# Summing the squares of the prompt's attention outputs with two float32r products on split squares

## The chip, the cores and the metric

The kernel runs on one core of a Trainium2 chip. The metric is the device time of one execution in microseconds; a lower time is better. The kernel before takes 1189.85 us (median of three runs, 1189.44 to 1191.15 us). Its profiled execution is a run of its own, with a time of its own (below).

## The reference

One inference step of a one-layer streaming encoder: 512 prompt tokens and 16 meta tokens of one stream, and 16 new tokens for each of 8 running streams (128 sample tokens). A large input projection feeds a gated short convolution and a differential attention with 8 heads; both branches are merged, normalised, and sent through a mixture of 32 experts. The change touches only the normalisation of each head's attention output, the last lines of this function:

```python
def diff_attention(q, k, v, q_chunk, k_chunk, lam, lam_init, subln_g):
    s = jnp.einsum('bqhmd,bkhmd->bhmqk', q, k).astype(jnp.float32) * (D_QK ** -0.5)
    ...
    o = jnp.einsum('bhqk,bkhd->bqhd', a.astype(v.dtype), v).astype(jnp.float32)
    o = o * lax.rsqrt(jnp.mean(o * o, axis=-1, keepdims=True) + RMS_EPS) * subln_g * (1.0 - lam_init)
    return o.astype(v.dtype)
```

Here `o` has 128 values (D_V) for each head and token, and its mean square is over these 128 values. All data are float32.

## The kernel before

The program has two parts. The first (`project_and_attend`) projects, attends and applies the two branch matrices; the second routes, runs the experts and combines. A barrier of all engines stands between them.

Precision is kept by splitting: a float32 operand becomes a rounded float32r part (`w_hi`, `x_hi`) and the remainder (`w_lo`, `x_lo`), and a product is three float32r matmuls (hi*hi, hi*lo, lo*hi). Of each pair ScalarE writes the hi part with a copy, and VectorE the lo part with a subtraction. Transposes, scores, values and the sum of squares are plain float32 matmuls instead; the trace shows each of these as two matmul records.

The first part runs eight heads. `turns` calls `body(i, units, attend)` with i = 0 (projections only), i = 1 to 7 (projections of head i and attention of head i-1, called here "turn i"), and i = 8 ("the last turn": attention of the last head, with no projections left). Each turn has eight steps, u = 0 to 7. In turns 1 to 7 a step is a `unit`: one projection (h, cg, bg, gc, ga, k, v, q) of 48 float32r matmuls, in two halves with a PSUM bank each, followed by a piece of the attention. In the last turn there are no units, and the products of the conv branch with its matrix, `branch_product(0, u)`, take their place; they are also 48 matmuls each. After the last turn, `second_branch` does the same for the attention branch, eight products.

No scheduler orders the work: each engine has its own program in program order, written out by `body` of that engine, and semaphores join them. Within one engine nothing passes an instruction that waits.

The sum of squares of turn i goes as follows. At u = 6 PE computes the attention output of 512 prompt tokens into `bank_o`, transposed: 128 values of the head on the partitions, tokens along the row (`prompt_values`). ScalarE copies it to `ya` and squares it into `square` (`take_output`, L638 and L639), and goes on to copy the rows of k (`take_rows`, L647 to L650). At u = 7, after the projection of q, PE multiplies `square` with a matrix of ones (`sum_squares`): L487 for the 128 sample tokens and L488 for the 512 prompt tokens, so that every partition holds the sum. ScalarE takes the square root (`take_roots`, L665 and L666) and then copies the rows of v, again L647 to L650. Much later VectorE takes the reciprocal and scales `ya` (`norm`, L921 and L924). In the last turn this is done at once (`norm_and_evict`, L951 to L957), in two halves, with the eviction of the last conv product between them.

PE's next work after `sum_squares` is: in turns 1 to 7 the transposes of v's rows (`turn_rows`, L477 to L481), then the next projection, and after nine of its matmuls `turn_cache` (L390), which waits for ScalarE to have taken v's rows out of `bank_t`. In the last turn it is `branch_product(0, 7)` (L361 to L363).

VectorE's program at u = 7 is: the lo part of the next weights, `split(i + 1, 0)` (L771), which waits for ScalarE's hi part (L548), and at the end `lay_out_q` (L965). ScalarE's L548 waits until PE has done with the product before the current one, since the buffer for weights is in two halves. In the last turn the step u = 6 of VectorE ends with the evictions of product 6 (L943) and the lo parts of two normalised heads, `split_head(4)` and `split_head(5)` (L933).

Of the kernel before, what the change touches and what calls it, by code (L numbers as in the profile page):

```python
# [24 lines left out]
F32 = mybir.dt.float32  # L25
F32R = mybir.dt.float32r
U32 = mybir.dt.uint32
I32 = mybir.dt.int32
ALU = mybir.AluOpType
ACT = mybir.ActivationFunctionType  # L30
AX = mybir.AxisListType

P = 128
D = 1024
KT = D // P
META, SEQ, STREAMS, NEW, PAST = 16, 512, 8, 16, 256
SAMPLE = STREAMS * NEW
T = META + SEQ + SAMPLE
TOK = SEQ + SAMPLE
# [20 lines left out]
NU = len(UNITS)  # L60
# [36 lines left out]
def slab(nc, ctx, name, floats):  # L97


    base = (nc.sbuf_base + 31) // 32 * 32  # L100
    ctx.enter_context(nc.sbuf_tensor(name, [P, floats], F32))
    return lambda name, shape, dt, at: nc.alloc_sbuf_tensor_at(name, shape, dt, offset=base + 4 * at)


def project_and_attend(nc, d, keep):

    with ExitStack() as ctx:
        sb = lambda name, shape, dt=F32: ctx.enter_context(nc.sbuf_tensor(name, shape, dt))
# [37 lines left out]
        state_rows = mixT[0:20, 0:2, :].rearrange("p a b -> p (a b)")  # L146
        last_rows = mixT[0:18, 0:2, :].rearrange("p a b -> p (a b)")
        gated = kT[:, 0:TOK]
        square, root, ones, eps, gain = sb("square", [P, TOK]), sb("root", [P, TOK]), sb("ones", [P, P]), sb("eps", [P, 1]), sb("gain", [P, 2])

        bank_u = [pb("bank_u0", [P, 512]), pb("bank_u1", [P, 512])]
        bank_s = [pb("bank_s0", [P, 1024]), pb("bank_s1", [P, 1024])]
        bank_t, bank_o = pb("bank_t", [P, 512]), pb("bank_o", [P, 512])
# [8 lines left out]
                 "k_cache_in", "v_cache_in", "t_full", "t_free", "o_full", "o_free", "r_full", "r_free",  # L162
                 "max_ready0", "max_ready1", "exp_done0", "exp_done1", "scores0", "scores1", "mix_ready",
                 "q_maps_ready", "kv_stored", "last_stored", "last_turned", "rows_copied",
                 "yc_hi_done", "yc_lo_done", "ya_hi_done", "ya_lo_done", "normed", "gate_ready", "merged_done", "merged_hi", "mix_meta_lo", "mix_meta_copied", "v_meta_done"]
        s = {n: sem("a_" + n) for n in names}
        x_in = [sem(f"a_x_in{b}") for b in range(TB)]
        w_in_sem = [sem("a_w_in0"), sem("a_w_in1")]
# [11 lines left out]
        fill_o = lambda i, n: 7 * i - 7 + n  # L180
# [3 lines left out]
        O_TURN, O_ROWS, O_SAMPLE, O_PROMPT, O_NORM = 2, 3, 4, 5, 6  # L184
# [98 lines left out]
        def _(pe):  # L283
# [199 lines left out]
            def sum_squares(i):  # L483


                pe.wait_ge(s["o_free"], fill_o(i, O_NORM) + 1)
                pe.matmul(bank_n, ones[:], square[:, SEQ:TOK], start=True, stop=True)  # L487
                pe.matmul(bank_o[:], ones[:], square[:, 0:SEQ], start=True, stop=True).then_inc(s["o_full"], 1)  # L488

            def turn_last():  # L490

# [49 lines left out]
        def _(act):  # L541
# [94 lines left out]
            def take_output(i, n, first, w):  # L636
                act.wait_ge(s["o_full"], fill_o(i, n) + 1)
                act.copy(ya[:, bass.ds(i - 1, 1), first:first + w].rearrange("p a t -> p (a t)"), bank_o[:, 0:w])  # L638
                act.activation(square[:, first:first + w], bank_o[:, 0:w], ACT.Square).then_inc(s["o_free"], 1)  # L639

            def take_rows(i, n):
# [125 lines left out]
        def _(v):  # L767
            def split(i, u, pair=None):
                n = NU * i + u if pair is None else 2 * pair + u
                v.wait_ge(s["split_hi"], n + 1)  # L770
                v.tensor_tensor(w_lo[:, u % 2], w_raw[:, u % 2], w_hi[:, u % 2].bitcast(F32), ALU.subtract).then_inc(s["split_lo"], 1)  # L771
# [10 lines left out]
                                ALU.subtract).then_inc(s["meta_lo"], 1)  # L782

            v.memset(ones[:], 1.0).then_inc(s["ones_ready"], 1)
            v.memset(eps[:], EPS)
            v.memset(q_maps[:], 0.0)
            v.drain()
# [52 lines left out]
            def evict_bg(i):  # L840
                n = NU * i + 2
                for half in range(2):
                    w = TOK // 2
                    v.wait_ge(s["half_done"], 2 * n + half + 1)
                    v.tensor_tensor(yc[:, bass.ds(i, 1), w * half:w * (half + 1)].rearrange("p a t -> p (a t)"),
                                    bank_u[half][:, 0:w], conv[:, w * half:w * (half + 1)], ALU.mult).then_inc(evicted[half], 1)

            def take_cache_last(i):
                for f in range(0, 5, 2):
                    v.wait_ge(s["t_full"], fill_t(i, f // 2) + 1)  # L850
                    w = P * min(4, 17 - 4 * f)
                    v.tensor_copy(kcT[:, 4 * P * f:4 * P * f + w], bank_t[:, 0:w]).then_inc(s["t_free"], 1)
# [73 lines left out]
            def split_conv():  # L926
                for k in range(KT):
                    v.wait_ge(s["yc_hi_done"], k + 1)
                    v.tensor_tensor(x_lo[:, k, 0:TOK], yc[:, k], x_hi[:, k, 0:TOK].bitcast(F32), ALU.subtract).then_inc(s["yc_lo_done"], 1)

            def split_head(k):
                v.wait_ge(s["ya_hi_done"], k + 1)
                v.tensor_tensor(ya_lo[:, k], ya[:, k], ya_hi[:, k].bitcast(F32), ALU.subtract).then_inc(s["ya_lo_done"], 1)  # L933
# [34 lines left out]
            def body(i, units, attend):  # L968
                for u in range(NU):
                    if not units and u == 0:  # L970
                        take_cache_last(i)
                    if u + 1 < NU:
                        split(i, u + 1)
                    else:
                        split(i + 1, 0)
                    if units and UNITS[u] == "cg":
                        if not attend:
                            v.wait_ge(s["hist_done"], 1)
                        evict_cg(i)
                    if units and not attend and u == 3:  # L980
                        prepare()
                    if units and UNITS[u] == "bg":
                        evict_bg(i)
                    if not units and u == NU - 1:
                        norm_and_evict(i)
                    elif not units and u > 0:
                        evict_branch(0, u, u % 2)
                    if attend:
                        if u == 0:
                            if units:  # L990
                                take_cache(i)
                            else:
                                split_conv()
                            maximum(i, 0, 4 * P)
                            if not units:
                                evict_branch(0, 0, 0)
                            scale_rows(i)
                            take_v_meta(i - 1)
                        if u == 1:
                            take_probT(i)  # L1000
                        if u == 2:
                            take_rows(i)
                        if 2 <= u <= 5:
                            take_turned(i, u - 2)
                        if 1 <= u <= 4:
                            maximum(i, u, keys(u - 1))
                            combine_maps(i, u - 1)
                    if not units:
                        for k in {3: (0,), 4: (1,), 5: (2, 3), 6: (4, 5), 7: (6,)}.get(u, ()):
                            split_head(k)  # L1010
                    if attend and u == 5 and not (isinstance(i, int) and i == 1):
                        norm(i - 1)
                if units:
                    lay_out_q(i)
# [905 lines left out]
```

## Time and profile before

| | |
|---|---|
| median of three runs | 1189.85 us |
| profiled execution, its own time | 1190.43 us |
| span of that execution | 1188.60 us |
| PE busy | 1149.0 us, 97% of the span |
| DVE (VectorE) busy | 740.2 us, 62% |
| ACT (ScalarE) busy | 596.6 us, 50% |
| mean granted TensorE clock | 0.985 |

Times inside the trace are microseconds from the start of the span. A matmul row shows a start and a duration; matmuls are pipelined, so that the next one starts before the duration of the last has passed, and the distance between two starts is what one costs. PEld is the weight load. A bracket at the end of a row is the time for which the engine sat idle before it, and the instruction that ended this. In the profile DVE is VectorE, ACT ScalarE, PE TensorE.

### The profile page before, as it was taken

The page shows a single profiled execution, that of the slowest core. Times are in us where ns is not written, and L with a number is a line of the kernel's source. Part 1 is how long each engine was busy: PE and PEld are TensorE (multiplying, and loading weights), DVE is VectorE, ACT ScalarE, POOL GpSimd, SP SyncE. Part 2 cuts the span into 40 slices and gives each one's busy share as a digit, 9 for nine tenths or more (in the row PEclk, how much of TensorE's full clock was granted, in tenths as well). Part 3 has the DMA queues.
Part 4 walks back from the last instruction along what each step waited for, and adds up shares of the span by engine and source line. Part 5 has one row for each costly group of instructions (what it writes and reads, how often), then busy time and mean ns, then how long its engine had stood idle before and what let it go on. Part 6 is the DMA issues. An engine that isn't in the chain of part 4 may idle for free. (4 is left out here: it accounts for less than half of the span.)

```text
span 1188.6 us, 20227 instructions
## 1 busy us (share of the span) xinstructions
PE 1149.0 (97%) x7088; PEld 1020.2 (86%) x7088; DVE 740.2 (62%) x1351; ACT 596.6 (50%) x1006; POOL 87.1 (7%) x91
## 2 busy tenths in 40 slices
PE   9999999999999999999989999898799999999997
PEld 8999999899999999999979899687688888878862
DVE  3326355365453654546555754557898999889945
ACT  3233344434344344343375632303688888888952
POOL 0000000000000000000000000011222222222113
PEclk9999999999999999999999999898799999999999
DMA  6623415225253152521533343823699999999917
GB/s 202 169 77 110 115 57 162 83 76 138 64 150 91 46 160 76 150 76 53 162 87 101 87 115 104 305 92 128 245 364 358 355 352 367 377 373 373 367 54 266
DMA packets 178475, 210.50 MB, mean 177 GB/s; under 512 B 14054, under 2 KB 141543, under 8 KB 178428
## 3 DMA queue, kind: packets, MB, share of 16 engines
q1 hardware_dynamic: 155440, 188.07, 47.8%
q10 hardware_dynamic: 13644, 10.77, 2.9%
q0 software_dynamic: 9344, 11.03, 2.7%
q8 instruction: 28, 0.46, 0.2%
q14 instruction: 19, 0.16, 0.0%
HBM read 200.19 MB, written 32.71 MB: 196 GB/s over the span
## 5 line engine op out<-in xcount | busy, mean ns | idle before, releaser
L345 PE MATMUL bank_u<-x_hi,w_hi 128*128 128x320 f32 (+1 forms) x1024 | 327.0, 319 | 0.4 <-DVE x_lo L776 0.4
L346 PE MATMUL bank_u<-x_lo,w_hi 128*128 128x320 f32 (+1 forms) x1024 | 319.2, 312 | 0.0
L347 PE MATMUL bank_u<-x_hi,w_lo 128*128 128x320 f32 (+1 forms) x1024 | 318.4, 311 | 0.0
L345 PEld LDWEIGHTS bank_u<-x_hi,w_hi 128*128 128x128 f32 x1024 | 192.7, 188 | 8.6 <-issue 7.0
L346 PEld LDWEIGHTS bank_u<-x_lo,w_hi 128*128 128x128 f32 x1024 | 193.1, 189 | 0.0
L347 PEld LDWEIGHTS bank_u<-x_hi,w_lo 128*128 128x128 f32 x1024 | 193.1, 189 | 0.0
L771 DVE TENSOR_TENSOR w_lo<-w_raw,w_hi 128x1024 fp32r<-128x1024 f32 x80 | 97.7, 1221 | 114.6 <-ACT w_hi L548 113.9
L548 ACT CAST w_hi<-w_raw 128x1024 fp32r<-128x1024 f32 x80 | 83.4, 1043 | 45.6 <-issue 28.4
L1514 PE MATMUL banks<-w_hi_space,xT_hi 128*128 128x512 f32 x256 | 103.6, 405 | 1.1 <-issue 1.1
L1516 PE MATMUL banks<-w_hi_space,xT_lo 128*128 128x512 f32 x256 | 100.6, 393 | 0.0
L1515 PE MATMUL banks<-w_lo_space,xT_hi 128*128 128x512 f32 x256 | 100.6, 393 | 0.0
L627 ACT ACTIVATE prob<-bank_s,neg_max 128x512 f32<-128x512 f32 (+4 forms) x80 | 45.7, 571 | 88.0 <-DVE neg_max L872 87.9
L1628 DVE TENSOR_TENSOR w_lo_space<-second_up,w_hi_space 128x1024 fp32r<-128x1024 f32 x64 | 75.5, 1219 | 5.3 <-ACT w_hi_space L1575 5.0
L1628 DVE TENSOR_TENSOR w_lo_space<-first_up,w_hi_space 128x1024 fp32r<-128x1024 f32 x61 | 71.9, 1218 | 7.2 <-ACT w_hi_space L1575 7.0
L1575 ACT CAST w_hi_space<-second_up 128x1024 fp32r<-128x1024 f32 x64 | 64.4, 1058 | 10.3 <-DMA second_up<-in_w_gate_up 5.5
L1236 POOL TENSOR_SCALAR of_block<-const_sb,picks,choice_id 128x32 f32<-128x32 f32 x16 | 7.5, 484 | 800.5 <-DVE picks L1310 800.5
L1575 ACT CAST w_hi_space<-first_up 128x1024 fp32r<-128x1024 f32 x60 | 60.2, 1059 | 10.4 <-DMA first_up<-in_w_gate_up 6.9
L1514 PEld LDWEIGHTS banks<-w_hi_space,xT_hi 128*128 128x128 f32 x256 | 48.7, 190 | 12.0 <-issue 2.4
L1516 PEld LDWEIGHTS banks<-w_hi_space,xT_lo 128*128 128x128 f32 x256 | 48.5, 189 | 10.4
L1515 PEld LDWEIGHTS banks<-w_lo_space,xT_hi 128*128 128x128 f32 x256 | 48.7, 190 | 9.1
L1535 PE MATMUL banks<-w_hi_space,aT_hi 128*128 128x512 f32 x128 | 50.0, 390 | 1.6 <-DVE aT_lo L1652 1.6
L1537 PE MATMUL banks<-w_hi_space,aT_lo 128*128 128x512 f32 x128 | 50.1, 391 | 0.0
(288 smaller groups left out, 2162.8 us busy)
## 6 DMA issues: line engine op xcount, KB each, us to landing
w_raw<-in_w_in SPq DMA_DIRECT2D x64, 512.0 KB, 4.1
first_up<-in_w_gate_up SPq DMA_DIRECT2D x16, 2048.0 KB, 12.1
second_up<-in_w_gate_up SPq DMA_DIRECT2D x16, 2048.0 KB, 12.0
first_down<-in_w_down SPq DMA_DIRECT2D x16, 1024.0 KB, 10.9
second_down<-in_w_down SPq DMA_DIRECT2D x16, 1024.0 KB, 11.0
k_cache<-in_cache_k SPq DMA_DIRECT2D x16, 512.0 KB
v_cache<-in_cache_v SPq DMA_DIRECT2D x16, 512.0 KB
w_raw<-in_w_branch SPq DMA_DIRECT2D x16, 512.0 KB, 4.4
```

The source lines that it names most:

```text
L345: pe.matmul(out, w_hi[:, u % 2, k, :], x_hi[:, k, cols], start=(k == 0), stop=False)
L346: pe.matmul(out, w_hi[:, u % 2, k, :], x_lo[:, k, cols], start=False, stop=False)
L347: last = pe.matmul(out, w_lo[:, u % 2, k, :], x_hi[:, k, cols], start=False, stop=(k == KT - 1))
L548: act.copy(w_hi[:, u % 2], w_raw[:, u % 2]).then_inc(s["split_hi"], 1)
L771: v.tensor_tensor(w_lo[:, u % 2], w_raw[:, u % 2], w_hi[:, u % 2].bitcast(F32), ALU.subtract).then_inc(s["split_lo"], 1)
L1514: pe.matmul(bank_g[par][:], xT_hi[:, par, k, :], up_hi[:, k, :], start=(k == 0), stop=False)
L1515: pe.matmul(bank_g[par][:], xT_hi[:, par, k, :], up_lo[:, k, :], start=False, stop=False)
L1516: last = pe.matmul(bank_g[par][:], xT_lo[:, par, k, :], up_hi[:, k, :], start=False, stop=(k == KT - 1))
L1535: pe.matmul(bank_d[:, cols], aT_hi[:, k, :], down_hi[:, par, k, cols], start=(k == 0), stop=False)
L1537: last = pe.matmul(bank_d[:, cols], aT_lo[:, k, :], down_hi[:, par, k, cols], start=False, stop=(k == 1))
L1575: act.copy(up_hi[:, 2 * x:2 * x + 2, :], up_raw[par][:, 2 * x:2 * x + 2, :]).then_inc(up_hi_done, 1)
L1628: v.tensor_tensor(up_lo[:, s, :], up_raw[par][:, s, :], up_hi[:, s, :].bitcast(F32), ALU.subtract).then_inc(up_lo_done, 1)
```

## The change

For the 512 prompt tokens, the one float32 product `ones x square` is replaced by two float32r products that add up in the same bank: `ones_r x square_hi` and `ones_r x square_lo`. ScalarE writes `square_hi` with a second Square of the same bank (the output type rounds it), ahead of the old one. VectorE subtracts it from `square` and writes the remainder `square_lo` over `square`, at step u = 7 behind `split(i + 1, 0)`; a new semaphore `square_split` tells PE, which waits for it between the two products. The ones in float32r are made once at the start. The 128 sample tokens stay as they were. The new buffers are `square_hi` and `ones_r`; `square` and `square_lo` share a place.

```diff
--- before.py
+++ after.py
@@ -146,7 +146,10 @@
         state_rows = mixT[0:20, 0:2, :].rearrange("p a b -> p (a b)")
         last_rows = mixT[0:18, 0:2, :].rearrange("p a b -> p (a b)")
         gated = kT[:, 0:TOK]
-        square, root, ones, eps, gain = sb("square", [P, TOK]), sb("root", [P, TOK]), sb("ones", [P, P]), sb("eps", [P, 1]), sb("gain", [P, 2])
+        square_place = slab(nc, ctx, "square_slab", TOK)
+        square, square_lo = square_place("square", [P, TOK], F32, 0), square_place("square_lo", [P, SEQ], F32R, 0)
+        square_hi, ones_r = sb("square_hi", [P, SEQ], F32R), sb("ones_r", [P, P], F32R)
+        root, ones, eps, gain = sb("root", [P, TOK]), sb("ones", [P, P]), sb("eps", [P, 1]), sb("gain", [P, 2])
 
         bank_u = [pb("bank_u0", [P, 512]), pb("bank_u1", [P, 512])]
         bank_s = [pb("bank_s0", [P, 1024]), pb("bank_s1", [P, 1024])]
@@ -162,7 +165,7 @@
                  "k_cache_in", "v_cache_in", "t_full", "t_free", "o_full", "o_free", "r_full", "r_free",
                  "max_ready0", "max_ready1", "exp_done0", "exp_done1", "scores0", "scores1", "mix_ready",
                  "q_maps_ready", "kv_stored", "last_stored", "last_turned", "rows_copied",
-                 "yc_hi_done", "yc_lo_done", "ya_hi_done", "ya_lo_done", "normed", "gate_ready", "merged_done", "merged_hi", "mix_meta_lo", "mix_meta_copied", "v_meta_done"]
+                 "yc_hi_done", "yc_lo_done", "ya_hi_done", "ya_lo_done", "normed", "gate_ready", "merged_done", "merged_hi", "mix_meta_lo", "mix_meta_copied", "v_meta_done", "square_split"]
         s = {n: sem("a_" + n) for n in names}
         x_in = [sem(f"a_x_in{b}") for b in range(TB)]
         w_in_sem = [sem("a_w_in0"), sem("a_w_in1")]
@@ -485,7 +488,9 @@
 
                 pe.wait_ge(s["o_free"], fill_o(i, O_NORM) + 1)
                 pe.matmul(bank_n, ones[:], square[:, SEQ:TOK], start=True, stop=True)
-                pe.matmul(bank_o[:], ones[:], square[:, 0:SEQ], start=True, stop=True).then_inc(s["o_full"], 1)
+                pe.matmul(bank_o[:], ones_r[:], square_hi[:], start=True, stop=False)
+                pe.wait_ge(s["square_split"], i)
+                pe.matmul(bank_o[:], ones_r[:], square_lo[:], start=False, stop=True).then_inc(s["o_full"], 1)
 
             def turn_last():
 
@@ -636,6 +641,8 @@
             def take_output(i, n, first, w):
                 act.wait_ge(s["o_full"], fill_o(i, n) + 1)
                 act.copy(ya[:, bass.ds(i - 1, 1), first:first + w].rearrange("p a t -> p (a t)"), bank_o[:, 0:w])
+                if n == O_PROMPT:
+                    act.activation(square_hi[:], bank_o[:], ACT.Square)
                 act.activation(square[:, first:first + w], bank_o[:, 0:w], ACT.Square).then_inc(s["o_free"], 1)
 
             def take_rows(i, n):
@@ -782,6 +789,8 @@
                                 ALU.subtract).then_inc(s["meta_lo"], 1)
 
             v.memset(ones[:], 1.0).then_inc(s["ones_ready"], 1)
+            v.drain()
+            v.tensor_copy(ones_r[:], ones[:])
             v.memset(eps[:], EPS)
             v.memset(q_maps[:], 0.0)
             v.drain()
@@ -927,6 +936,10 @@
                 for k in range(KT):
                     v.wait_ge(s["yc_hi_done"], k + 1)
                     v.tensor_tensor(x_lo[:, k, 0:TOK], yc[:, k], x_hi[:, k, 0:TOK].bitcast(F32), ALU.subtract).then_inc(s["yc_lo_done"], 1)
+
+            def split_square(i):
+                v.wait_ge(s["o_free"], fill_o(i, O_PROMPT) + 2)
+                v.tensor_tensor(square_lo[:], square[:, 0:SEQ], square_hi[:].bitcast(F32), ALU.subtract).then_inc(s["square_split"], 1)
 
             def split_head(k):
                 v.wait_ge(s["ya_hi_done"], k + 1)
@@ -981,6 +994,8 @@
                         prepare()
                     if units and UNITS[u] == "bg":
                         evict_bg(i)
+                    if attend and u == NU - 1:
+                        split_square(i)
                     if not units and u == NU - 1:
                         norm_and_evict(i)
                     elif not units and u > 0:
```

The instructions of PE in the last turn, from the end of `branch_product(0, 6)` to the start of `branch_product(0, 7)`, before and then in the changed kernel, each row with the semaphores that it waits for (`a_` is the prefix of the first part's semaphores):

```order
L361 MATMUL bank_u<-x_hi,w_hi 128x320
L362 MATMUL bank_u<-x_lo,w_hi 128x320
L363 MATMUL bank_u<-x_hi,w_lo 128x320
L487 MATMUL bank_s<-square,ones 128x128 [waits a_o_free]
L488 MATMUL bank_o<-square,ones 128x512
L361 MATMUL bank_u<-x_hi,w_hi 128x320 [waits a_evicted0,a_split_lo]
L362 MATMUL bank_u<-x_lo,w_hi 128x320
```

```order
L364 MATMUL bank_u<-x_hi,w_hi 128x320
L365 MATMUL bank_u<-x_lo,w_hi 128x320
L366 MATMUL bank_u<-x_hi,w_lo 128x320
L490 MATMUL bank_s<-square,ones 128x128 [waits a_o_free]
L491 MATMUL bank_o<-square_hi,ones_r 128x512
L493 MATMUL bank_o<-square_lo,ones_r 128x512 [waits a_square_split]
L364 MATMUL bank_u<-x_hi,w_hi 128x320 [waits a_evicted0,a_split_lo]
L365 MATMUL bank_u<-x_lo,w_hi 128x320
```

L488 has become L491 and L493, and L493 waits for VectorE; the whole next product stands behind it.

The instructions of VectorE (DVE) in the last turn, from the evictions of product 6 to the normalisation of the last head, before and then in the changed kernel:

```order
L943 TENSOR_TENSOR yc<-bank_u,gate 128x320 [waits a_half_done,a_gate_ready]
L943 TENSOR_TENSOR yc<-bank_u,gate 128x320 [waits a_half_done]
L933 TENSOR_TENSOR ya_lo<-ya,ya_hi 128x640 [waits a_ya_hi_done] x2
L771 TENSOR_TENSOR w_lo<-w_raw,w_hi 128x1024 [waits a_split_hi]
L951 RECIPROCAL root<-root 128x320 [waits a_o_free]
L954 TENSOR_TENSOR yc<-bank_u,gate 128x320 [waits a_half_done,a_gate_ready]
```

```order
L956 TENSOR_TENSOR yc<-bank_u,gate 128x320 [waits a_half_done,a_gate_ready]
L956 TENSOR_TENSOR yc<-bank_u,gate 128x320 [waits a_half_done]
L946 TENSOR_TENSOR ya_lo<-ya,ya_hi 128x640 [waits a_ya_hi_done] x2
L778 TENSOR_TENSOR w_lo<-w_raw,w_hi 128x1024 [waits a_split_hi]
L942 TENSOR_TENSOR square_lo<-square,square_hi 128x512 [waits a_o_free]
L964 RECIPROCAL root<-root 128x320 [waits a_o_free]
```

The new subtraction L942 stands behind three lo parts, and ahead of the reciprocal.

## Rows read from the trace of the kernel before

**Rows 1.** Page, part 1: engine, busy us (share of the span) and instructions.
```profile
PE 1149.0 (97%) x7088; PEld 1020.2 (86%) x7088; DVE 740.2 (62%) x1351; ACT 596.6 (50%) x1006; POOL 87.1 (7%) x91
```

**Rows 2.** The line's own view of L488, all eight turns.
```profile
L488 PE MATMUL bank_o<-square,ones x16: 592/594/596, 147.9 to 677.0; 128*128 128x512 f32 x16
```

**Rows 3.** Timeline of PE, turn 1: start, duration, instruction, [idle before].
```profile
147.90 1.02 PE L488 MATMUL bank_o<-square,ones 128*128 128x512 f32 x2
148.76 0.60 PE L477 MATMUL bank_t<-const_sb,vT 128*128 128x128 f32 x4
...
150.62 0.31 PE L347 MATMUL bank_u<-x_hi,w_lo 128*128 128x328 f32 x1
151.09 0.66 PE L390 MATMUL bank_t<-const_sb,k_cache 128*128 128x128 f32 x4 [0.15 <-ACT v_rows L647]
```

**Rows 4.** Timeline of PE in the expert stage, two float32r matmuls of 512 columns.
```profile
892.06 0.39 PE L1516 MATMUL banks<-w_hi_space,xT_lo 128*128 128x512 f32 x1
892.29 0.39 PE L1514 MATMUL banks<-w_hi_space,xT_hi 128*128 128x512 f32 x1
```

**Rows 5.** Timeline of ACT, turn 1, around the squares and around the roots.
```profile
140.66 0.60 ACT L639 ACTIVATE square<-bank_o 128x512 f32<-128x512 f32 x1
...
147.88 0.42 ACT L597 COPY qT<-bank_u 128x320 f32<-128x320 f32 x1 [2.94 <-PE bank_u L347]
148.32 1.28 ACT L665 ACT_TABLE_LOAD   x1
```

**Rows 6.** Waits of PE: line, waited for, us in total, times, longest.
```profile
PE bank_t L390 <- ACT v_rows L647: 1.7, 7, 0.7
```

**Rows 7.** Timeline of DVE, turn 2: the instruction ahead of the new subtraction.
```profile
220.86 1.23 DVE L771 TENSOR_TENSOR w_lo<-w_raw,w_hi 128x1024 fp32r<-128x1024 f32 x1 [6.81 <-ACT w_hi L548]
```

**Rows 8.** Timeline of PE, turn 2: the product whose second half will wait.
```profile
223.70 1.02 PE L488 MATMUL bank_o<-square,ones 128*128 128x512 f32 x2
```

**Rows 9.** Timeline of PE, last turn, end of product 6 to start of product 7.
```profile
676.56 1.02 PE L488 MATMUL bank_o<-square,ones 128*128 128x512 f32 x2
...
677.57 0.31 PE L362 MATMUL bank_u<-x_lo,w_hi 128*128 128x320 f32 x1
677.72 0.31 PE L363 MATMUL bank_u<-x_hi,w_lo 128*128 128x320 f32 x1
```

**Rows 10.** Timeline of DVE, last turn.
```profile
676.54 0.49 DVE L943 TENSOR_TENSOR yc<-bank_u,gate 128x320 f32<-128x320 f32 x1 [1.59 <-PE bank_u L363]
676.95 1.55 DVE L933 TENSOR_TENSOR ya_lo<-ya,ya_hi 128x640 fp32r<-128x640 f32 x2
678.41 1.22 DVE L771 TENSOR_TENSOR w_lo<-w_raw,w_hi 128x1024 fp32r<-128x1024 f32 x1
680.57 2.15 DVE L951 RECIPROCAL root<-root 128x320 f32<-128x320 f32 x1 [0.94 <-ACT root L666]
682.64 0.43 DVE L954 TENSOR_TENSOR yc<-bank_u,gate 128x320 f32<-128x320 f32 x1
...
685.04 0.43 DVE L954 TENSOR_TENSOR yc<-bank_u,gate 128x320 f32<-128x320 f32 x1
```

**Rows 11.** Timeline of ACT, last turn, the root of the 512 prompt tokens.
```profile
679.86 0.68 ACT L666 ACTIVATE root<-bank_o,eps 128x512 f32<-128x512 f32 x1
```

**Rows 12.** Timeline of PE, first product of the second branch.
```profile
684.33 0.31 PE L363 MATMUL bank_u<-x_hi,w_lo 128*128 128x320 f32 x1
684.47 0.31 PE L361 MATMUL bank_u<-ya_hi,w_hi 128*128 128x320 f32 x1
...
685.52 0.42 PE L361 MATMUL bank_u<-ya_hi,w_hi 128*128 128x320 f32 x1 [0.45 <-DVE yc L954]
```

**Rows 13.** Stretches: us, busy (x) of PE, PEld, DVE, ACT, POOL, PEclk, DMA share, GB/s.
```profile
677.00:685.00 8.00, 8.00 (x53) 7.57 (x51) 7.06 (x7) 4.12 (x6) 0.00 (x0) 1.00 0.37 109
...
746.60:753.40 6.80, 5.51 (x13) 4.36 (x14) 4.97 (x5) 4.06 (x4) 0.00 (x0) 0.50 0.96 373
```

**Rows 14.** Timeline of PE, first instruction after the barrier of the two parts.
```profile
747.89 0.79 PE L1126 MATMUL banks<-w_hi_space,x_hi 128*128 128x512 f32 x1 [5.69 <-DVE w_lo_space L1257]
```

## The prediction

> **What bounds the kernel now.** I read first who is busy: PE is, for 97% of the span [rows 1], so an edit counts by what it does to the time at which PE's next instruction can start. Then the line that goes: L488 has 16 records, two for each of 8 products [rows 2]. In turn 1 they start at 147.90 and the next instruction at 148.76 [rows 3], so one product costs PE 0.86 us, 6.9 us in all.
>
> Then what PE waits for soon after. Its whole list of waits has one entry near this place: L390 waits 7 times, 1.7 us together, for ScalarE's copy of v's rows [rows 6]. The reader is to see in [rows 3] that the nine matmuls ahead of it end with one that starts at 150.62, that its successor could start 0.15 later, near 150.8, and that L390 starts at 151.09 behind an idle bracket. So in turns 1 to 7 PE is not the last to arrive here. ScalarE is, and what it did before decides. After the second eviction of q (147.88) it loads a table from 148.32 for 1.28 us, and the roots and the copies of v's rows come behind that [rows 5]. The table load starts while the old product still runs (147.90 + 1.02 = 148.92, [rows 3]). So it does not wait for the product, and the root finds the sum ready when the load ends at 149.60. This chain starts from the end of the q projection and does not hang on how long L488 takes.
>
> Last, the last turn by itself. There, behind L488, PE goes directly into a product of 48 matmuls with no wait: L488 starts at 676.56, the second matmul of the product at 677.57, the third 0.15 later [rows 9]. So the first one streams from 677.42.
>
> **What the change does in turns 1 to 7.** Two float32r matmuls of 512 columns are 0.23 us apart [rows 4]; two of them cost 0.46 instead of 0.86, a gain of 0.40 us on PE per turn, if the second doesn't wait. Does it? The tightest case is turn 2. L771 starts there at 220.86 [rows 7]. ScalarE has one more Square of 512 ahead of it, at most 0.60 us [rows 5], so L771 starts near 221.46 and hands on after 1.23 - 0.08 us. (The 0.08: VectorE starts the next instruction that much before the end of the last, as 676.54 + 0.49 against 676.95 in [rows 10].) The new subtraction, 128x512, is in no row. Nearest are 0.49 us for 320 columns and 1.55 us for two of 640, some 0.82 each since they overlap by 0.08 [rows 10]. These are its bounds; on the line between them 512 columns take 0.69. It ends near 223.3. PE wants it behind the first product, at 223.70 + 0.23 = 223.93 [rows 8]. So it is on time by some 0.6 us, and there is no new wait.
>
> The 0.40 us gained is not kept. L390 waits for ScalarE, whose chain has not moved, so PE arrives 0.40 us sooner and its idle of 0.15 becomes 0.55. Gain of turns 1 to 7: 0. That holds from both sides: even if float32r matmuls behind float32 ones cost up to the 0.43 of half an old product, PE would be no later than before. The extra Square costs nothing either, since ScalarE sits idle for 2.94 us before the second eviction of q [rows 5]. The cover is gone only if it grew by five times. The new subtraction falls into a gap of VectorE, which waits 6.81 us ahead of L771 [rows 7]. The cast of ones at the start stands where VectorE has nothing to do but wait for the first tile; I put it at 0, and unhidden it would be under the 0.49 us of a 320-column instruction [rows 10].
>
> **What it does in the last turn.** Here PE reaches the sum of squares at the end of product 6, with VectorE just as busy. Its program has the eviction of product 6 (676.54), two lo parts of heads (676.95) and L771 (678.41, 1.22 us), without a pause [rows 10]. The new subtraction stands behind all of them. Step by step:
> - it starts at 678.41 + 1.22 - 0.08 = 679.55 and ends, with 0.69, at 680.24;
> - PE starts 0.05 us after VectorE's release (685.04 + 0.43 against 685.52, [rows 10, 12]), at 680.29. Until then it has run only the first half, from 676.56, and stands idle for some 3.3 us;
> - the matmul costs 0.23, and a first matmul after a wait 0.1 more (0.42 long against 0.31, [rows 12]). Product 7 streams from 680.62, where it streamed from 677.42: a delay of 3.20 us.
>
> The 0.40 that this turn's product saves is in that number already. Who is behind? Product 7 queues behind L493 on PE. On ScalarE the root waits for the sum, which ends near 680.7. The table is loaded by then, and two activations (the second 0.68 long, [rows 11]) bring the root to about 681.7, where VectorE starts the reciprocal at 680.57 now [rows 10]. Its first half ends near 683.8, before the first half of product 7 is there (680.62 + 24 x 0.147 + 0.16 = 684.3; the 48 matmuls stand between 677.42 and 684.47, [rows 9, 12], 0.147 each). Eviction and second reciprocal (2.06) end near 686.7, and the last matmul of product 7 at 684.33 + 0.31 + 3.20 = 687.84 [rows 12]. So VectorE is ready, and PE stays the one that is late.
>
> A part is given back. Now PE loses time in the second branch's first product because the second half's bank is evicted late: it would arrive at 684.47 + 3 x 0.147 = 684.91 and starts at 685.52 [rows 12], since VectorE had the reciprocal in hand. After the change that eviction starts at 687.88, lasts 0.43 and lets PE go at 688.36. Against 685.52 that is 2.84 us. From there on the second branch runs on PE, and behind it stands a barrier, so everything later starts 2.84 us later.
>
> Sum: 0 + 2.84 us. With the bounds of the subtraction (0.49 to 0.82) 2.6 to 3.0. The profiled execution took 1190.43 us (span 1188.60, and 1.83 around it), so its like would take 1193.3. It lies 0.58 above the median of the runs, so I forecast 1189.85 + 2.84 = 1192.7, with 1192.1 to 1193.4 as the case's own range.
>
> **The rivals.**
> *The stall also costs clock.* PE idles 3.3 us between dense matmuls. Between the two parts of the program it idles 5.69 us before 747.89 [rows 14], so from 742.20; from 746.6 the granted clock is 0.50, the level of 1.2 GHz, for 6.80 us, while it is 1.00 from 677 to 685 [rows 13]. If the new stall sets off such a stretch in dense matmuls, half of it is lost: 3.4 us more, 1196.1. Against it: there the clock fell 4.4 us into the idle time, later than this stall lasts, and PE is dense on both sides of it. I give it 13%.
> By the Trainium skill ("TensorE: Matmul & The Clock Gate", section "Why this matters for your kernels") idle gaps of PE between bursts of matmuls are to be kept short, or the clock goes back to its lower level. By that rule this case's time would be 1196.1; the trace shows the effect for the longer gap only.
>
> *Not slower: the gain in turns 1 to 7 stays.* If the chain of ScalarE moved with the product, or the idle brackets at L390 had another cause, 7 x 0.40 = 2.8 us would stay and cancel the loss: 1189.85 + 2.84 - 2.8 = 1189.9. It decides where the table load waits for the sum. Against it: it starts at 148.32, before the sum is there, and the bracket names ScalarE. 8%.
>
> *Faster: the change does all that it is said to.* 8 x 0.40 = 3.2 us gained, 1186.6. This needs VectorE to have the last turn's remainder by 676.79, when it has not even started L933. 3%.
>
> *The subtraction is late in turns 1 to 7 too.* If it took over 1.3 us there, PE would wait at L493; the first 0.55 us of that fall into the idle time at L390, so only beyond 1.8 us does it cost. At 2.1 us, more than the 1.22 us of a lo part of 1024 columns, seven turns would add 1.6 us and the last turn 1.4: 1195.7. 3%.
>
> **How the numbers follow.** The forecast has 73%. A difference of 0.2%, 2.4 us, is about what a measurement of this kernel can tell from none; the forecast's 2.84 lies just above it, so of its 73% I put 55 to slower, 17 to within and 1 to faster. With the clock (13) and the late subtraction (3) slower is 0.71; with the kept gain (8) within is 0.25; and with the full gain (3) faster is 0.04. The range is 1191.0 to 1196.3: it takes in both slower rivals, and leaves out the two below.
>
> **What would show it right or wrong.** In the changed kernel's trace: two matmuls 0.23 apart in place of 0.86; L390's row (L393 there) with an idle bracket of about 0.55 for ScalarE in turns 1 to 6 and 1.1 in turn 7; a wait of PE at L493 once, 3.3 us, for `square_lo`; and no stretch at 0.50 near 680. The forecast is wrong if the brackets at the cache's transposes don't grow, if L493 waits under 2 us in the last turn, or if the clock falls there.

## The result and the profile after

The changed kernel takes 1194.8 us (median of 6 runs, 1193.33 to 1198.41), the kernel before, run beside it, 1189.88 us. The ratio is 1.0044 with a 95% interval of 1.0033 to 1.0055: slower by 3.9 to 6.5 us. I had forecast 1192.7, a loss of 2.84 us, with a range to 1196.3. The sign and the place were right. The loss is 4.9 us instead of 2.84, and what I had as a rival at 13%, a fall of the clock behind the stall, came on top of the forecast. By the last of my signs ("if the clock falls there") the forecast is wrong, although the time lies in its range.

The profiled execution took 1193.99 us, its span 1192.2 us. The first view is the list of PE's waits (line, waited for, us in total, times, longest), which answers to [rows 6]:

```profile
PE bank_t L393 <- ACT v_rows L654: 4.5, 7, 1.1
PE bank_o L493 <- DVE square_lo L942: 3.3, 1, 3.3
```

The wait for v's rows has grown from 1.7 to 4.5 us in the same seven places, and a wait for the remainder is there once. Turn 1 of PE, answering to [rows 3]:

```profile
147.49 0.38 PE L490 MATMUL bank_s<-square,ones 128*128 128x128 f32 x2
147.63 0.47 PE L491 MATMUL bank_o<-square_hi,ones_r 128*128 128x512 f32 x1
147.94 0.39 PE L493 MATMUL bank_o<-square_lo,ones_r 128*128 128x512 f32 x1
148.18 0.60 PE L480 MATMUL bank_t<-const_sb,vT 128*128 128x128 f32 x4
...
150.91 0.66 PE L393 MATMUL bank_t<-const_sb,k_cache 128*128 128x128 f32 x4 [0.56 <-ACT v_rows L654]
```

The kernel before has, ahead of L488, the same product of the sample tokens:

```profile
147.68 0.38 PE L487 MATMUL bank_s<-square,ones 128*128 128x128 f32 x2
```

From L490 to L480 it is 0.69 us, where it was 1.08 (147.68 to 148.76), so 0.39 us are saved. From L490 to the cache's transposes it is 3.42, as before (3.41): the idle time took all of it. VectorE in turn 1, the two lo parts:

```profile
144.94 1.22 DVE L778 TENSOR_TENSOR w_lo<-w_raw,w_hi 128x1024 fp32r<-128x1024 f32 x1 [11.63 <-ACT w_hi L553]
146.08 0.68 DVE L942 TENSOR_TENSOR square_lo<-square,square_hi 128x512 fp32r<-128x512 f32 x1
```

The subtraction ends at 146.76, PE wants it at 147.94. In turn 2, the tightest, it ends at 223.00 and PE wants it at 223.76. Last turn of VectorE, answering to [rows 10]:

```profile
676.86 1.55 DVE L946 TENSOR_TENSOR ya_lo<-ya,ya_hi 128x640 fp32r<-128x640 f32 x2
678.33 1.22 DVE L778 TENSOR_TENSOR w_lo<-w_raw,w_hi 128x1024 fp32r<-128x1024 f32 x1
679.46 0.68 DVE L942 TENSOR_TENSOR square_lo<-square,square_hi 128x512 fp32r<-128x512 f32 x1
```

PE in the last turn and at the second branch's first product, answering to [rows 9, 12]:

```profile
666.73 0.47 PE L468 MATMUL bank_o<-mixT_meta,v_meta 96*128 96x512 f32 x1 [1.44 <-ACT mixT_meta L639]
...
676.39 0.48 PE L491 MATMUL bank_o<-square_hi,ones_r 128*128 128x512 f32 x1
680.20 0.51 PE L493 MATMUL bank_o<-square_lo,ones_r 128*128 128x512 f32 x1 [3.33 <-DVE square_lo L942]
680.54 0.31 PE L364 MATMUL bank_u<-x_hi,w_hi 128*128 128x320 f32 x1
...
682.32 0.47 PE L364 MATMUL bank_u<-x_hi,w_hi 128*128 128x320 f32 x1
...
689.95 0.41 PE L364 MATMUL bank_u<-ya_hi,w_hi 128*128 128x320 f32 x1 [0.22 <-DVE yc L967]
```

The remainder comes at 680.14, PE goes on at 680.20 (forecast 680.29), product 7 streams from 680.54 (forecast 680.62). Then a matmul lasts 0.47 us where one lasts 0.31. The stretches (us, busy time of PE, PEld, DVE, ACT, POOL, then the granted clock) say why, answering to [rows 13]:

```profile
677.00:681.20 4.20, 1.00 (x6) 0.95 (x7) 3.15 (x4) 2.93 (x5) 0.00 (x0) 1.00 0.68 203
681.30:684.70 3.40, 3.40 (x14) 3.40 (x14) 2.15 (x1) 1.00 (x2) 0.00 (x0) 0.50 0.00 0
684.80:692.00 7.20, 6.98 (x48) 6.72 (x47) 4.99 (x6) 1.10 (x2) 0.00 (x0) 1.00 0.14 34
```

From 681.3 to 684.7 the granted clock is 0.50, the level of 1.2 GHz, though PE had been working again since 680.2. Before that it had been idle for 3.33 us.

A good measure within a trace is the distance from the value product of the last turn (L465 before, L468 here) to the second half of the second branch's first product. It lies wholly inside the stage in question, and what differs elsewhere from run to run is not in it. The row of the kernel before that it starts from is this one, the end is in [rows 12]:

```profile
666.83 0.47 PE L465 MATMUL bank_o<-mixT_meta,v_meta 96*128 96x512 f32 x1 [1.43 <-ACT mixT_meta L634]
```

It was 685.52 - 666.83 = 18.69 us, and is 689.95 - 666.73 = 23.22: 4.53 us more. I call it the *distance* below.

The same can be done for turns 1 to 7: from the start of turn 1's sum of squares (L487 before, L490 here) to the value product of the last turn. I call this the *seven turns*. It was 666.83 - 147.68 = 519.15 us, and is 666.73 - 147.49 = 519.24. The start of turn 1 itself differs by up to 1.2 us between the profiles of this document (147.46 to 148.66), so the time at which the last turn begins is no measure of what a change in these turns is worth.

### The profile page after: what moved, and what is told of

It is laid out like the page before. It is cut to its first block and busy times, and to the rows that moved or that the text cites. A ratio compares the mean times of both kernels' runs of the same rounds, so it can differ in the third digit from the quotient of the medians.

```text
span 1192.2 us, 20245 instructions
## 1 busy us (share of the span) xinstructions
PE 1146.6 (96%) x7088; PEld 1020.4 (86%) x7088; DVE 745.7 (63%) x1360; ACT 600.4 (50%) x1014; POOL 87.2 (7%) x91
```

## The experiments

Times are medians, ratios are to the kernel before on the same chip. That kernel's median was 1190.21 us beside `turns_only`, `last_only`, `filler` and `early_sub`, 1189.7 beside `sub_first`, `bare_wait` and the two `rows_first` kernels, and 1190.2 beside the last four of the table. The last column is the stretch of granted clock 0.50 in the last turn of the profiled execution.

| kernel | us | ratio, 95% interval | seven turns | distance | stretch at 0.50 |
|---|---|---|---|---|---|
| before | 1189.88 | | 519.15 | 18.69 | none |
| changed | 1194.8 | 1.0044, 1.0033 to 1.0055 | 519.24 | 23.22 | 3.4 us |
| turns_only | 1189.77 | 1.0001, 0.9991 to 1.0011 | 519.23 | 18.69 | none |
| last_only | 1195.06 | 1.0043, 1.0030 to 1.0057 | 519.15 | 23.19 | 3.4 us |
| filler | 1193.38 | 1.0028, 1.0018 to 1.0037 | 519.25 | 21.65 | none |
| early_sub | 1190.55 | 1.0002, 0.9993 to 1.0010 | 519.23 | 18.70 | none |
| sub_first | 1194.26 | 1.0037, 1.0024 to 1.0050 | 519.24 | 20.52 | none |
| bare_wait | 1195.28 | 1.0041, 1.0028 to 1.0054 | 519.21 | 23.24 | 3.4 us |
| rows_first_before | 1189.06 | 0.9993, 0.9984 to 1.0002 | 517.65 | 18.69 | none |
| rows_first_early | 1186.87 | 0.9970, 0.9958 to 0.9982 | 514.73 | 18.70 | none |
| after_again | 1194.73 | 1.0038, 1.0025 to 1.0052 | 519.20 | 24.22 | 6.8 us |
| filler_again | 1194.34 | 1.0037, 1.0023 to 1.0051 | 519.22 | 21.66 | none |
| sub_first_again | 1193.42 | 1.0030, 1.0019 to 1.0041 | 519.23 | 22.04 | 3.4 us |
| table_early | 1185.96 | 0.9968, 0.9956 to 0.9979 | 513.93 | 18.69 | none |

**Which turns?** In `turns_only` the new form stands in turns 1 to 7 alone, in `last_only` in the last turn alone:

```diff
 def sum_squares(i):
     ...
     pe.matmul(bank_n, ones[:], square[:, SEQ:TOK], start=True, stop=True)
+    if isinstance(i, int) and i == HEADS:
+        pe.matmul(bank_o[:], ones[:], square[:, 0:SEQ], start=True, stop=True).then_inc(s["o_full"], 1)
+        return
     pe.matmul(bank_o[:], ones_r[:], square_hi[:], start=True, stop=False)
```

The dots stand for lines left out, here and in the cuts below. In `last_only` the condition is reversed, and the one wait that is left counts to 1. The second Square and the subtraction are left out in the same turns as the new products.

> The new form of the sum of squares in turns 1 to 7 only; in the last turn the old float32 product. My theory: the 0.40 us that PE gains in each of the seven turns is handed to the wait for ScalarE's copy of v's rows, so the time is that of the kernel before, within 0.5 us (1189.4 to 1190.4), and PE's idle time at the cache's transposes stays at 4.5 us as in the changed kernel. Rival (the gain stays and the whole loss in the last turn is larger): 2.8 us faster than before, 1187.1.

> The new form in the last turn only, the old product in turns 1 to 7. My theory: the whole loss of the changed kernel is here, so its time is that of the changed kernel, 1193.3 to 1198 with a median near 1194.8 and the same wide spread between runs. Rival (part of the loss comes from the seven turns): within 1192 to 1193.

Measured: no change against before, and the whole loss. PE's wait for v's rows is 4.5 us in `turns_only` and 1.6 in `last_only`. So seven new products, seven subtractions and seven more Squares change nothing that can be measured (the seven turns take 519.23 us with them and 519.15 without), and the eighth costs all.

**Is it the wait alone?** `bare_wait` is the kernel before with one wait:

```diff
 def sum_squares(i):
     ...
     pe.matmul(bank_n, ones[:], square[:, SEQ:TOK], start=True, stop=True)
+    if isinstance(i, int) and i == HEADS:
+        pe.wait_ge(s["split_lo"], NU * (HEADS + 1) + 1)
     pe.matmul(bank_o[:], ones[:], square[:, 0:SEQ], start=True, stop=True).then_inc(s["o_full"], 1)
```

> The kernel before with one wait added and nothing else: in the last turn PE waits, between the product of the 128 sample tokens and that of the 512 prompt tokens, for the lo part of the next weights (the instruction behind which the changed kernel's subtraction stands). PE idles about 3.0 us. Theory: a wait of this length at this place is the whole effect, 2.7 us by the delay and up to 3.4 us more by the clock: median 1193 to 1195.5 and runs as far apart as those of the changed kernel. Rival (the float32r products or the extra Square do part of it): below 1191.5.

Its waits show a single new entry, and the distance is that of the changed kernel:

```profile
PE bank_o L490 <- DVE w_lo L773: 3.0, 1, 3.0
```

So the loss needs no new arithmetic. A wait of PE behind the same queue of VectorE makes it.

**How much is the clock's?** `filler` keeps the wait and gives PE work during it:

```diff
     pe.matmul(bank_o[:], ones_r[:], square_hi[:], start=True, stop=False)
+    if isinstance(i, int) and i == HEADS:
+        for _ in range(14):
+            pe.matmul(bank_t[:], ones_r[:], square_hi[:], start=True, stop=True)
     pe.wait_ge(s["square_split"], i)
```

> The changed kernel with 14 float32r matmuls of 512 columns into a bank that nobody reads, put between the two products of the last turn; PE waits for the same subtraction, but is busy until shortly before. Theory (stall plus clock): the wait stays, so product 7 starts as late as in the changed kernel, but the stretch at the granted clock of 0.50 near 681 to 685 is gone, and the time is 2.8 us above before, 1192.4 to 1193.1, with a spread of about 1 us as in the kernel before. Rival (the clock has no part, the excess over 2.8 us is something else in the second branch): 1194.8 as in the changed kernel.

PE in the last turn, with the filler as L494:

```profile
667.91 0.47 PE L468 MATMUL bank_o<-mixT_meta,v_meta 96*128 96x512 f32 x1 [1.43 <-ACT mixT_meta L642]
...
677.55 0.48 PE L491 MATMUL bank_o<-square_hi,ones_r 128*128 128x512 f32 x1
677.87 3.38 PE L494 MATMUL bank_t<-square_hi,ones_r 128*128 128x512 f32 x14
681.36 0.50 PE L496 MATMUL bank_o<-square_lo,ones_r 128*128 128x512 f32 x1
...
689.56 0.42 PE L364 MATMUL bank_u<-ya_hi,w_hi 128*128 128x320 f32 x1 [0.22 <-DVE yc L970]
```

The second product starts 13.45 us behind L468, in the changed kernel 680.20 - 666.73 = 13.47: the wait is the same. The clock stays at 1.00, and the distance is 21.65 instead of 23.22. So of 4.53 us lost, 2.96 are the wait's and 1.57 the clock's. The total time, 0.0028 or 3.3 us above before (2.1 to 4.4), holds the 2.96. Its runs lie 4.2 us apart, where I expected about 1, and those of the kernel before beside it 4.6.

> The changed kernel as it is, on one chip with the next two, to size the clock's part. In its earlier profile product 7 was followed by a stretch of 3.41 us at 0.50, and PE reached the second half of the second branch's first product 4.5 us late. Expected: again such a stretch near 681 and a median 1.0 to 2.5 us above that of filler_again. If the stretch were an accident of one execution, it is missing here and both medians agree.

> The kernel with the filler matmuls during PE's wait, again, beside after_again. Expected: no stretch at 0.50 between 20 and 740 us, the second half of the second branch's first product starts 22.7 us (within 1.1) behind the start of the last turn's value product, against 23.2 in the changed kernel's profile and 18.7 before; time 3.0 us above before. (The filler profile gave 21.65; 18.69 before.)

The fall is no accident of one profile. This time it came during the stall already and lasted twice as long:

```profile
679.30:686.00 6.70, 5.67 (x21) 5.58 (x22) 3.12 (x3) 1.87 (x4) 0.00 (x0) 0.50 0.29 87
```

The distance was 24.22, so the clock cost 2.6 us. In `filler_again` it stayed at 1.00 once more, with 21.66 (my expectation named 22.7 for this number, an error: it had the 21.65 of the first profile beside it). By whole times, however, these two kernels are only 0.4 us apart (1194.73 and 1194.34), less than the 1.0 to 2.5 that I expected and within what either varies. All runs together lean the way of the traces: measured from the mean of the kernel before beside them, the 23 runs with a bare stall of about 3 us or more (the changed kernel twice, `last_only`, `bare_wait`) are 4.8 us above it and the 16 with the filler 3.7, a difference of 1.1 us with an interval of 0.3 to 2.0. The size of the clock's share rests on the traces.

**How long must the stall be?** `sub_first` moves VectorE's new subtraction ahead of the split of the next weights:

```diff
 for u in range(NU):
     ...
+    if attend and u == NU - 1:
+        split_square(i)
     if u + 1 < NU:
         split(i, u + 1)
     else:
         split(i + 1, 0)
     ...
-    if attend and u == NU - 1:
-        split_square(i)
```

> The changed kernel with the new subtraction ahead of the split of the next weights in all turns, so in the last turn one lo part of 1024 columns (1.14 us) less stands before it. The stall of PE becomes 2.2 instead of 3.3 us. By the wait alone the time is 1.6 us above before, 1191.5. If a stretch at the clock of 0.50 follows a stall of this length too, it is 1193.2 or more with a wide spread between runs; if only the longer stall sets it off, 1191.5 with runs within 1 us.

> The kernel whose stall is 2.2 us, again. Its first profile showed no stretch at 0.50 near 680 and took 1190.94, while the four other runs took 1193.9 to 1195.6. If the clock falls in some executions and not in others after a stall of this length, this run has times on both sides of 1192.5 once more, and its profile may fall on either side; if the first profile was the rule, all runs lie near 1191.5.

PE stood idle for 2.19 us in both profiles:

```profile
679.16 0.51 PE L493 MATMUL bank_o<-square_lo,ones_r 128*128 128x512 f32 x1 [2.19 <-DVE square_lo L942]
```

```profile
679.23 0.50 PE L493 MATMUL bank_o<-square_lo,ones_r 128*128 128x512 f32 x1 [2.19 <-DVE square_lo L942]
```

One had no stretch at 0.50 and a distance of 20.52, the other one of 3.4 us and 22.04. The same stretch of both, the first and the second kernel profile:

```profile
679.70:683.00 3.30, 3.30 (x24) 3.30 (x23) 2.69 (x2) 1.56 (x3) 0.00 (x0) 1.00 0.42 125
```

```profile
679.70:683.00 3.30, 3.30 (x15) 3.30 (x14) 2.77 (x2) 1.56 (x3) 0.00 (x0) 0.50 0.46 138
```

24 matmuls against 15 in the same time. So it is not the length alone that decides; a stall of 2.2 us may or may not cost clock. The runs lie between 1190.94 and 1196.44. The wait by itself costs 20.52 - 18.69 = 1.83 us (I had worked out 1.6).

**Does the change pay without the wait?** `early_sub` moves the subtraction further up in the last turn, and in turns 1 to 7 as in `sub_first`:

```diff
+    if attend and units and u == NU - 1:
+        split_square(i)
     if u + 1 < NU:
         split(i, u + 1)
     else:
         split(i + 1, 0)
+    if not units and u == NU - 2:
+        split_square(i)
     ...
-    if attend and u == NU - 1:
-        split_square(i)
```

> The changed kernel with VectorE's new subtraction moved up: in the last turn to step u = 6, ahead of the evictions of product 6, in turns 1 to 7 ahead of the split of the next weights. Theory: no wait of PE for the remainder anywhere, no stretch at 0.50 near 681, and product 7 starts 0.4 us sooner than before; but this gain is lost in the first product of the second branch, whose second half waits for the evictions behind ScalarE's roots, so the time is that of before, 1189.4 to 1190.4. Rival (the gains count once the wait is gone): 1186.6.

No wait for the remainder is left, and the time is that of before. In the last turn PE is earlier at the second branch, and waits longer there for the eviction behind the root; in [rows 12] that bracket was 0.45:

```profile
685.93 0.42 PE L364 MATMUL bank_u<-ya_hi,w_hi 128*128 128x320 f32 x1 [0.86 <-DVE yc L967]
```

So all eight gains are there and all eight are covered, seven by the wait for v's rows and one by the wait for the eviction behind the root, which is 0.41 us longer.

**Taking away the cover.** In `rows_first_before` and `rows_first_early` ScalarE copies v's rows ahead of the roots in turns 1 to 7, in the kernel before and in `early_sub`:

```diff
-def take_rows(i, n):
+def take_rows(i, n, between=None):
     ...
     act.copy(rows[0:META, 5, :], bank_r[0:META, P:2 * P]).then_inc(s["r_free"], 1)
+    if between is not None:
+        between(i)
     ...
-    if u == 7:
+    if u == 7 and not units:
         take_roots(i)
     ...
-    take_rows(i, u - 6)
+    take_rows(i, u - 6, take_roots if attend and u == 7 else None)
```

> The kernel before, with ScalarE's copies of v's rows put ahead of the roots in turns 1 to 7 (their stores stay behind them). Theory (PE waits at the cache's transposes for these copies and what stands ahead of them): its idle time there, 1.7 us in seven waits and the slots lost with it, goes; the time falls by 1.5 to 2 us, to 1188. What could be late next is the root, which frees the bank of the second group of transposes. Rival (the idle time there is not on the path, or the root's bank takes its place): no change.

> The changed kernel with the subtraction moved up as in early_sub and the copies of v's rows ahead of the roots as in rows_first_before. Theory (the product's gain was hidden only by ScalarE's chain): both gains show, 1.5 to 2 us and 7 x 0.4 = 2.8 us, together 4.3 to 4.8 below before, 1185.3; and 2.8 below rows_first_before. Rival (a second limit stands right behind the first): not more than 0.5 below rows_first_before.

The wait for v's rows is gone in both, and one for the root stands in its place, once, in turn 7:

```profile
PE bank_o L393 <- ACT root L675: 1.7, 1, 1.7
```

The seven turns are in these rows, first of `rows_first_before`, then of `rows_first_early`:

```profile
148.27 0.38 PE L487 MATMUL bank_s<-square,ones 128*128 128x128 f32 x2
...
665.92 0.47 PE L465 MATMUL bank_o<-mixT_meta,v_meta 96*128 96x512 f32 x1 [1.43 <-ACT mixT_meta L634]
```

```profile
148.06 0.38 PE L490 MATMUL bank_s<-square,ones 128*128 128x128 f32 x2
...
662.79 0.47 PE L468 MATMUL bank_o<-mixT_meta,v_meta 96*128 96x512 f32 x1 [1.43 <-ACT mixT_meta L639]
```

They take 517.65 and 514.73 us, where the kernel before takes 519.15. The reordering alone gives 1.50 us, the lower end of what I expected. With the new products it gives 4.42, also as expected. The difference is 2.92 us, 0.42 per turn: the gain of the new form, visible now that its cover is gone. In whole times `rows_first_early` is 2.1 to 5.0 us below before, which holds the 4.42, and `rows_first_before` is not clear of no change.

`table_early` lets ScalarE take the square root of one column behind the eviction of q, so that the table is loaded sooner:

```diff
     evict_half(i, u, half)
     ...
+    if attend and u == 7:
+        act.activation(inv[:, 3:4], eps[:, 0:1], ACT.Sqrt)
```

> rows_first_early with one more small instruction: ScalarE takes a square root of one column directly behind the second eviction of q, so that the table is loaded while PE still works on the sum of squares, ahead of the copies of v's rows. In rows_first_early the copies wait 0.69 us for PE's transposes and the table load of 1.28 us comes behind them, and the root then holds back PE once, for 1.7 us in turn 7. Expected: the table load ends later than the transposes by about 0.6 us, so v's rows come 0.6 us later than in rows_first_early, still ahead of PE in turns 1 to 6; the wait for the root in turn 7 shrinks from 1.7 to about 1 us. Time 0.5 to 1 us below rows_first_early, 1186.2. Rival (the later copies make PE wait in seven turns again): above 1187.

PE's waits for ScalarE shrink from 1.7 us to two of 0.4, and the seven turns take 513.93 us, 0.80 less than in `rows_first_early`:

```profile
PE bank_o L393 <- ACT root L675: 0.4, 1, 0.4
PE bank_t L393 <- ACT v_rows L654: 0.4, 1, 0.4
```

1185.96 us, ratio 0.9968 (0.9956 to 0.9979): 2.5 to 5.2 us below the kernel before. Its gain over `rows_first_early` is in the trace and does not show in the ratios.

## Why the prediction was right, and where it was not

*Turns 1 to 7, gain 0.* Right, and for the reason given. The gain on PE was put at 0.40 and is 0.39, but that these agree is in part luck: the two new matmuls cost 0.31 and 0.24 us to the next start, 0.55 together and not 0.46, and 0.08 were saved ahead of them, where the product of the sample tokens costs 0.14 and had cost 0.22. The idle bracket was put at 0.55 and is 0.56 in turn 1; in turn 7 it was put at 1.1 and is 1.13. `turns_only` shows the sum, `rows_first_early` that ScalarE's chain was the cover.

*The subtraction.* Taken as 0.69 us between bounds of 0.49 and 0.82; 0.68 was measured.

*The last turn's wait.* 3.3 us forecast, 3.33 found; the place in VectorE's queue was right. Its net cost was put at 2.84, and without the clock it is 2.96. About half of the 0.12 can be read: I had the eviction last 0.43, as behind a reciprocal, and it lasts 0.49 when it follows a wait for PE (VectorE's row at 689.40 in the changed kernel).

*What was wrong is the clock.* I let the stall cost no clock, because in the kernel before the clock had fallen 4.4 us into an idle time, "later than this stall lasts". That step fails in two ways. A fall need not come inside the stall: in the changed kernel it came at 681.3, 4.4 us after PE had last worked (676.39 + 0.48), with PE at work again for 1.1 us. I compared the delay of the fall with the length of the stall, as if restarting took it back. And the delay is not fixed: in `after_again` the clock fell at 679.3, 2.3 us after PE had last worked (676.51 + 0.48) and during the stall, with the same code. `sub_first` and `sub_first_again` show that a stall of 2.2 us is enough in one execution and not in another. The price of the rival, half of a stretch of 6.8 us, was the upper end: 1.57 us with a stretch of 3.4, 2.6 with one of 6.8, part of which fell into the stall itself, where it costs nothing.

*Behind the barrier.* I let the shift pass through unchanged. It does not. PE's first instruction behind the barrier:

```profile
752.69 0.79 PE L1141 MATMUL banks<-w_hi_space,x_hi 128*128 128x512 f32 x1 [6.06 <-DVE w_lo_space L1272]
```

It starts 4.80 us later than in [rows 14]: the 4.53, less 0.10 by which the last turn began sooner, and an idle time that is 0.37 longer. The stretch at 0.50 there, answering to the second line of [rows 13], came only 3.0 us later:

```profile
749.60:756.30 6.70, 3.61 (x9) 2.84 (x10) 4.29 (x5) 4.09 (x4) 0.00 (x0) 0.50 0.74 265
```

PE worked 3.61 us of it instead of 5.51. Half of the difference would be 0.95 us, and some 0.84 came back, as the next wait of PE shows, before and then in the changed kernel, 3.96 us apart:

```profile
821.98 1.94 PE L1138 MATMUL banks<-const_sb,yc 128*128 128x128 f32 x8 [2.48 <-DVE yc L1286]
```

```profile
825.94 1.94 PE L1153 MATMUL banks<-const_sb,yc 128*128 128x128 f32 x8 [2.47 <-DVE yc L1301]
```

The rest up to the difference of 3.6 in the spans goes at waits of the second part: PE waits 5.02 us instead of 5.37 for the first expert's rows, which DMA brings, and is 3.6 us late behind it.

The 0.37 can be placed but not explained. VectorE stands still ahead of the last sum of the two branches, for 0.46 us in which it waited for nothing that the profile shows:

```profile
747.62 0.83 DVE L1039 TENSOR_TENSOR yc<-kT,yc 128x640 f32<-128x640 f32 x1 [0.46 <-issue]
```

The kernel before has no bracket there. It is missing in `turns_only`, `last_only`, `bare_wait` and `rows_first_before` too, and stands in all the other kernels.

*The range.* The time lies inside it because it was drawn to take in this rival. The case's own range, 1192.1 to 1193.4, misses the measured 1194.8.

*What stays open.* The profiled pair differs by 3.6 us, the medians by 4.9. Runs of one kernel differ by up to 5.1 us in the changed one, and by up to 4.6 in the one before. I have profiles of two executions of the changed kernel, with two lengths of the stretch. Whether this explains its spread is open. Against it stands that a stretch of 3.4 us alone does not make a run slow: the profiled execution of `bare_wait` (1192.5 us) and that of `sub_first_again` (1191.48) have one, and each is the fastest of the runs taken with it (6 and 9).

## What to carry to other kernels

A faster instruction on the busiest engine gains nothing where that engine waits shortly behind it; look at the next idle bracket and at what its releaser's chain starts from. Where an edit makes one engine wait for a new product of another, read the consumer's place in every copy of the loop: here seven turns had the time and the peeled last one had the whole queue ahead of it. And price a stall of PE between dense matmuls with the clock that may fall behind it; in `early_sub` moving the producer up by one step of the program took stall and fall away and cost nothing that could be measured.

## What the runs showed of the hardware

- A stall of PE of 3.33 us (three profiles) or 2.96 us (one, `bare_wait`) between dense matmuls came with a stretch at 1.2 GHz each time, and one of 2.19 us in one of two. The stretches began 2.3 to 4.4 us after PE had last worked, in four of the five after it had started again. They were 3.4 or 6.8 us long, and cost 1.5 to 2.6 us. This agrees with what the Trainium skill says ("TensorE: Matmul & The Clock Gate", section "Why this matters for your kernels"), that idle gaps between bursts bring the clock down; I had given it too little.
- 14 matmuls that nobody reads, issued during the stall, kept the clock at 1.00, its level of 2.4 GHz, in both profiles (`filler`, `filler_again`).
- Two float32r matmuls of 512 columns on split data cost 0.39 us less than the float32 one, measured to the start of what follows, and 0.42 us per turn over the seven turns once nothing covered it.
